# Gated expert outputs accumulated on the scaled residual stream, and the last LayerNorm's weights on VectorE

### What is the reference?

```python
def moe_ffn(h, w_router, b_router, wg, wu, wd):
    ...
    for e in range(N_EXPERTS):
        out = out + combine[:, e:e + 1] * swiglu(t, wg[e], wu[e], wd[e])
    return out.reshape(shape)
...
        f_x = channel_mixer(ln_modulate(x, sh2x, sc2x), l)
        x = ln_affine(ALPHA * x + gt2x * f_x, ln2_g[l], ln2_b[l])
```

### What does the change do?

The residual of the latent tokens is multiplied by ALPHA once, on ScalarE, before the first job. The result of a job is multiplied by the gate on VectorE before it is split (in PSUM for the heavy part, into `y2` for the second part, in `y_l` for the light jobs), and `weigh` adds to `x_res` in place of `f_acc`. After the loops the scatters and spreads use other banks, and the last LayerNorm of each token tile is done as soon as its two halves are weighed, with gain and bias in two fused passes on VectorE.

```diff
+            act.wait_ge(xn_ready, tiles_before[4])
+            act.activation(x_res[:, 2:4, :], x_res[:, 2:4, :], ACT.Copy, scale=ALPHA).then_inc(x_scaled, 1)
+            act.wait_ge(mod_done, mod_at[(1, 11)] + 1)
+            for c in LIGHT:
+                m, wide = LIGHT[c], D // HALVES[c]
+                for i in range(HALVES[c]):
+                    ins = act.activation(gate_l[c][i * m:(i + 1) * m, :],
+                                         gate2[i * m:(i + 1) * m, 1, i * wide:(i + 1) * wide], ACT.Copy)
+            ins.then_inc(x_scaled, 1)
...
-            def outputs_hi(base):
-                act.wait_ge(w_used, base + n_split)
-                act.activation(y_hi[:, :], psum[:, 4:6, :].rearrange("p b n -> p (b n)"), ACT.Copy).then_inc(yhi_ok, 1)
+            def outputs_hi(i):
+                for dh in range(2):
+                    act.wait_ge(y_gated, 2 * i + (dh + 1))
+                    act.activation(y_hi[:, dh * 512:(dh + 1) * 512], psum[:, 4 + dh, :], ACT.Copy).then_inc(yhi_ok, 1)
...
-                outputs_hi(base)
-                act.wait_ge(y_zero, 1 if two else i + 1)
-                act.activation(y2, psum[:, 6, :], ACT.Copy).then_inc(y2_ok, 1)
+                outputs_hi(g)
...
             def weigh(n, src, at, done):
                 t, dh = divmod(n, 2)
-                acc = f_acc[:, t, dh * 512:(dh + 1) * 512]
+                acc = x_res[:, 2 + t, dh * 512:(dh + 1) * 512]
...
-            def outputs_lo(i):
-                dve.wait_ge(yhi_ok, i + 1)
-                low(y_lo[:, :], psum[:, 4:6, :].rearrange("p b n -> p (b n)"), y_hi[:, :]).then_inc(y_dve, 1)
+            def outputs_lo(base, i):
+                dve.wait_ge(w_used, base + n_split)
+                for dh in range(2):
+                    dve.tensor_tensor(psum[:, 4 + dh, :], psum[:, 4 + dh, :], gate2[:, 1, dh * 512:(dh + 1) * 512],
+                                      ALU.mult).then_inc(y_gated, 1)
+                for dh in range(2):
+                    dve.wait_ge(yhi_ok, 2 * i + (dh + 1))
+                    cols = slice(dh * 512, (dh + 1) * 512)
+                    low(y_lo[:, cols], psum[:, 4 + dh, :], y_hi[:, cols]).then_inc(y_dve, 1)
...
-                outputs_lo(g)
+                outputs_lo(base, g)
+                dve.wait_ge(y_zero, 1 if two else i + 1)
+                dve.tensor_tensor(y2, psum[:, 6, :], gate_l["h"], ALU.mult).then_inc(y2_ok, 1)
...
+                        if b == NFC - 1:
+                            ins.then_inc(l_sum_ok[c], 1)
+                            dve.wait_ge(l_sum_ok[c], g + 1)
+                            ins = dve.tensor_tensor(y_l[c], y_l[c], gate_l[c], ALU.mult)
                         ins.then_inc(l_add_ok[c], 1)
...
+            outputs_lo(twos * JOB_CHUNKS + total * BODY[False], total)
+            dve.wait_ge(ln_in, 32 * 4)
             for n in range(4):
                 dve.wait_ge(sc_mm, total * 4 + (n + 1))
-                weigh(n, psum[:, 4 + n, :], total, sc_ok)
+                weigh(n, psum[:, (6, 7, 4, 5)[n], :], total, sc_ok)
                 dve.wait_ge(sc_ok, total * 4 + (n + 1))
                 dve.wait_ge(l_sc_mm["q"], total * 4 + (n + 1))
-                weigh(n, psum[:, 2:4, 0:256], total + twos + total, l_sc_ok["q"])
-
-            dve.wait_ge(l_sc_ok["q"], total * 4 + 4)
-            for t in range(2):
-                for dh in range(2):
-                    residual(2 + t, dh, f_acc[:, t, dh * 512:(dh + 1) * 512], gate2)
-                if t == 0:
-                    dve.wait_ge(ln_in[3], 32)
-                normalise(stats_before[4] + t, x_res[:, 2 + t, :], z_sb[:, t, :], z_scaled)
+                at = 2 if n % 2 == 0 else 0
+                weigh(n, psum[:, at:at + 2, 0:256], total + twos + total, l_sc_ok["q"])
+                if n % 2 == 0:
+                    continue
+
+                t = n // 2
+                dve.wait_ge(l_sc_ok["q"], total * 4 + (n + 1))
+                src, k = x_res[:, 2 + t, :], stats_before[4] + t
+                dve.bn_stats(bn[:, 0, :], src[:, 0:512])
+                link(dve.bn_stats(bn[:, 1, :], src[:, 512:1024]))
+                dve.bn_aggr(ln_mv[:, k % 4, :], bn).then_inc(var_ready, 1)
+                dve.wait_ge(var_ready, k + 1)
+                dve.scalar_tensor_tensor(out=z_sb[:, t, :], in0=src, scalar=ln_mv[:, k % 4, 0:1], in1=ln_last[0],
+                                         op0=ALU.subtract, op1=ALU.mult).then_inc(z_scaled, 1)
+                dve.wait_ge(std_ready, k + 1)
+                link(dve.reciprocal(ln_rstd[:, k % 4:k % 4 + 1], ln_std[:, k % 4:k % 4 + 1]))
+                dve.wait_ge(z_scaled, norms_before[4] + t + 1)
+                dve.scalar_tensor_tensor(out=src, in0=z_sb[:, t, :], scalar=ln_rstd[:, k % 4:k % 4 + 1],
+                                         in1=ln_last[1], op0=ALU.mult, op1=ALU.add).then_inc(x_new, 1)
...
-            for t in range(2):
-                weights_of(4, 2 + t, t)
```

More of the change, by code:

```diff
@@ L481, in build @@
         at[0] = 8192
-        f_acc = part(2 * D).rearrange("p (t n) -> p t n", t=2)
+        gate_l = {"h": part(512), "q": part(256)}
         route_c = part(R_END)
@@ L567, in build @@
         x_in = [sem(f"x_in{t}") for t in range(TT)]
-        ln_in = [sem(f"ln_in{i}") for i in range(4)]
-        route_in = sem("route_in")
+        ln_in = sem("ln_in")
+        route_in = bmod_in
         out_done = sem("out_done")
@@ L615, in build @@
         st_mm, st_ok = sem("st_mm"), sem("st_ok")
+        x_scaled, y_gated = sem("x_scaled"), sem("y_gated")
         y_zero, yhi_ok, y_dve, y2_ok = sem("y_zero"), sem("yhi_ok"), sem("y_dve"), sem("y2_ok")
@@ L624, in build @@
         l_turn_mm, l_at_ok = of_light("l_turn_mm"), of_light("l_at_ok")
-        l_add_ok = of_light("l_add_ok")
+        l_add_ok, l_sum_ok = of_light("l_add_ok"), of_light("l_sum_ok")
         l_st_mm, l_st_ok = of_light("l_st_mm"), of_light("l_st_ok")
@@ L725, in load_ln @@
                     dst = ln_last[a] if i == 3 else ln_rows[:, a, :]
-                    sp.dma_start(dst, v.partition_broadcast(P)).then_inc(ln_in[i], 16)
+                    sp.dma_start(dst, v.partition_broadcast(P)).then_inc(ln_in, 16)
             for n in range(n_static):
@@ L1346, in pair_body @@
                         if n == 0:
-                            pe.wait_ge(y_dve, g + 1)
+                            pe.wait_ge(y_dve, 2 * g + 2)
                             pe.wait_ge(y2_ok, g + 1)
@@ L1451, in _ @@
                 pair_body(False, pe.snap(i + twos), twos, total)
-            pe.wait_ge(y_dve, total + 1)
             pe.wait_ge(st_ok, total + 1)
@@ L1458, in _ @@
             for n in range(4):
[L1459 to L1462, removed]
+                if n < 2:
+                    pe.wait_ge(y_dve, 2 * total + n + 1)
+                scatter(n, (6, 7, 4, 5)[n], False)
+                if n >= 2:
+                    pe.wait_ge(l_sc_ok["q"], total * 4 + n - 1)
+                spread("q", n, (2, 3) if n % 2 == 0 else (0, 1))
         @block.scalar
@@ L1748, in gathered, with pair_body @@
                    .then_inc(xg_act, 1)
-            def outputs_hi(base):
-                act.wait_ge(w_used, base + n_split)
-                act.activation(y_hi[:, :], psum[:, 4:6, :].rearrange("p b n -> p (b n)"), ACT.Copy).then_inc(yhi_ok, 1)
-            def pair_body(two, g, i=None):
+            def outputs_hi(i):
+                for dh in range(2):
+                    act.wait_ge(y_gated, 2 * i + (dh + 1))
+                    act.activation(y_hi[:, dh * 512:(dh + 1) * 512], psum[:, 4 + dh, :], ACT.Copy).then_inc(yhi_ok, 1)
+            def pair_body(two, g):
                 base, turns = in_body(act, two, g, twos)
@@ L1815, in _ @@
             with act.Fori(0, ones) as i:
-                pair_body(False, act.snap(i + twos), i)
-            outputs_hi(twos * JOB_CHUNKS + total * BODY[False])
+                pair_body(False, act.snap(i + twos))
+            outputs_hi(total)
             for t in range(2):
@@ L2089, in add_mixer @@
                     residual(t, 1, psum[:, t - t0[l], :], gate1)
-                dve.wait_ge(ln_in[2 * l], 32)
+                dve.wait_ge(ln_in, 32 * (2 * l + 1))
                 norm_chain(2 * l + 1, add_mixer)
@@ L2136, in _ @@
             dve.memset(need[:, 3:4], 1.0)
-            link(dve.memset(f_acc, 0.0))
-            dve.tensor_copy(sel_slot[:, :, :].rearrange("p t n -> p (t n)"), f_acc[:, 0, 0:2 * P]).then_inc(st_ok, 1)
-            dve.wait_ge(route_in, 32)
+            dve.wait_ge(l_add_ok["q"], 1)
+            dve.tensor_copy(sel_slot[:, :, :].rearrange("p t n -> p (t n)"), y_l["q"]).then_inc(st_ok, 1)
+            dve.wait_ge(route_in, 16 + 32)
             dve.wait_ge(r_mm, 2)
@@ L2243, in weigh, with pair_body @@
                                          in1=acc, op0=ALU.mult, op1=ALU.add).then_inc(done, 1)
-            def outputs_lo(i):
-                dve.wait_ge(yhi_ok, i + 1)
```

(30 more changed lines are left out.)

### What does the profiler show before the change?

How to read it: one execution, slowest core, us unless ns; L and a number is a source line. 1 busy time by engine, 2 the same in 40 slices (tenths; PEclk the granted TensorE clock), 3 DMA queues, 4 the chain that set the end, 5 groups by cost and what they waited for, 6 DMA issues and landing times.

```text
span 2388.3 us, 33461 instructions
## 1 busy us (share of the span) xinstructions
PE 2111.7 (88%) x13205; PEld 1447.7 (61%) x13205; DVE 960.5 (40%) x1437; ACT 733.1 (31%) x1025; POOL 614.1 (26%) x356
## 2 busy tenths in 40 slices
PE   6988899994999999688788499999899999998884
PEld 3444467773877878454577366566565666566663
DVE  2344521355222345534324633334343333344445
ACT  2035532124112233124433032223332223334441
POOL 0012312253122222302234112322222332223332
PEclk8999999996999999799899699999999999999996
DMA  7211024531354423111166168989978989979991
GB/s 264 92 40 36 19 88 159 171 111 30 117 170 142 140 88 100 46 51 36 37 230 227 38 273 352 370 335 420 420 294 331 363 320 421 420 308 400 420 420 58
DMA packets 151425, 499.15 MB, mean 209 GB/s; under 512 B 8268, under 2 KB 71884, under 8 KB 108132
## 3 DMA queue, kind: packets, MB, share of 16 engines
q1 hardware_dynamic: 151268, 496.96, 54.7%
HBM read 495.88 MB, written 1.05 MB: 208 GB/s over the span
## 4 chain that ended last, share of the span: by engine, by line
PE 67%; DVE 9%; issue 8%; DMA 7%; POOL 5%; ACT 2%; POOLq 0%; SPq 0%; DVEq 0%; ACTq 0%
PE psum L789 65%; DMA e_ring<-in_experts 4%; POOL w_lo L2455 3%; DMA e_more<-in_experts 1%; POOL reg_p L2423 1%; PE psum L1019 1%; DVE stat L2020 1%; DVE x_res L1903 1%; DVE reg_q L2013 1%; DMA ring<-in_w_in 1%; DVE stat L1853 1%; DVE reg_r L1902 1%; ACT w_hi L1495 1%; DVE stat L1854 1%; DVE w_lo L1863 0%
## 5 line engine op out<-in xcount | busy, mean ns | idle before, releaser
L2455 POOL TENSOR_TENSOR w_lo<-e_ring,w_hi 128x512 fp32r<-128x512 f32 x92 | 212.0, 2306 | 531.2 <-PE psum L789 277.5
L789 PE MATMUL psum<-e_ring,reg_q 128*32 128x128 f32 (+3 forms) x4320 | 300.6, 330 | 15.4 <-DMA e_ring<-in_experts 5.0
L2388 POOL TENSOR_TENSOR w_lo<-ring,w_hi 128x512 fp32r<-128x512 f32 (+1 forms) x74 | 172.8, 2335 | 544.4 <-ACT w_hi L1495 544.3
L1863 DVE TENSOR_TENSOR w_lo<-ring,w_hi 128x1536 fp32r<-128x1536 f32 (+1 forms) x74 | 127.2, 1722 | 369.1 <-ACT w_hi L1495 369.1
L789 PEld LDWEIGHTS psum<-e_ring,reg_q 128*32 128x32 f32 (+1 forms) x4320 | 180.2, 119 | 124.4 <-issue 70.6
L1495 ACT ACTIVATE w_hi<-ring 128x2048 fp32r<-128x2048 f32 (+1 forms) x74 | 133.0, 1799 | 394.6 <-PE psum L789 107.2
L1765 ACT ACTIVATE w_hi<-e_ring 128x2048 fp32r<-128x2048 f32 x92 | 175.7, 1911 | 218.7 <-DMA e_ring<-in_experts 218.3
L1863 DVE TENSOR_TENSOR w_lo<-e_ring,w_hi 128x1536 fp32r<-128x1536 f32 x92 | 171.1, 1862 | 148.5 <-PE psum L789 104.1
L789 PE MATMUL psum<-reg_q 96*128 96x512 f32 (+4 forms) x300 | 128.7, 557 | 19.1 <-ACT reg_v L1628 10.1
L789 PE MATMUL psum<-h_hi,w_hi 128*128 128x512 f32 x352 | 140.3, 399 | 5.5 <-issue 5.5
L789 PE MATMUL psum<-e_more,reg_q 128*32 128x256 f32 (+3 forms) x1280 | 142.2, 413 | 3.4 <-DMA e_more<-in_experts 3.4
(11 more groups left out here) (291 smaller groups left out, 3846.7 us busy)
## 6 DMA issues: line engine op xcount, KB each, us to landing
e_ring<-in_experts SPq DMA_DIRECT2D x240, 1024.0 KB, 10.1
e_more<-in_experts SPq DMA_DIRECT2D x96, 1024.0 KB, 10.6
ring<-in_w_mod SPq DMA_DIRECT2D x48, 1024.0 KB, 8.0
ring<-in_w_in SPq DMA_DIRECT2D x22, 1024.0 KB, 5.3
ring<-in_w_ff_gate SPq DMA_DIRECT2D x11, 1024.0 KB, 5.3
ring<-in_w_ff_up SPq DMA_DIRECT2D x11, 1024.0 KB, 5.4
ring<-in_w_ff_down SPq DMA_DIRECT2D x10, 1024.0 KB, 4.9
ring<-in_w_ao SPq DMA_DIRECT2D x8, 1024.0 KB, 5.5
```

The costliest lines, as they stand in the source:

```text
L789: ins = pe.matmul(o, lhs, rhs, start=start, stop=stop, **kw)
L1863: return dve.tensor_tensor(dst, src, hi.bitcast(F32), ALU.subtract)
L2388: pool.tensor_tensor(w_lo[:, n % SLOTS, a:size], ring[:, n % SLOTS, a:size], w_hi[:, q % HIS, a:size].bitcast(F32), ALU.subtract).then_inc ...
L2455: pool.tensor_tensor(lo_slot[slot][:, LO_DVE:SLOT], e_slot[slot][:, LO_DVE:SLOT], w_hi[:, (n_split + t) % HIS, LO_DVE:SLOT].bitcast(F32), ...
```

### What were the times without the change?

| what | value |
|---|---|
| time before, median of 3 runs | 2392.97 us (2383.64 to 2404.89) |
| profiled execution | 2390.13 us, span 2388.3 us |
| PE (TensorE) busy | 2111.7 us, 88% |
| DVE (VectorE) busy | 960.5 us, 40% |
| ACT (ScalarE) busy | 733.1 us, 31% |
| POOL (GpSimd) busy | 614.1 us, 26% |
| DMA, HBM read | 495.88 MB, 208 GB/s over the span |

### What was predicted before the run?

Bounds: TensorE at three expert-job starts, then a serial VectorE and GpSimd chain at the end. Products end at 2351.9, store at 2374.2: 14 us saved, 0.5 charged for gating; predicted 2379.5 us, range 2366 to 2393.

### Did it help?

New time over old: 0.9952, so close to no change.

The changed kernel takes 2376.39 us (median of 17 runs, 2366.73 to 2395.68); the kernel before, measured beside it in 17 runs, takes 2387.97 us. The ratio is 0.9952, with a 95% interval of 0.9933 to 0.9970: faster by 0.5%, or 7 to 16 us, and so within 1%.

What follows compares the result with a forecast made beforehand.

Steps and rivals of the forecast that it cites:

- first scatter: Tail start: after two gate products of 0.69 us and half a y_lo pass, it can start near 2354.0, about as before.
- first tile weighed: Tail: the first token tile is weighed by half of TensorE's 9.3 us of scatters and spreads, near 2359.6 us.
- first tile's norm ends: Tail, VectorE: statistics 1.5, two passes of 1.22 and reciprocal 0.2 us, ending near 2363.8.
- second tile weighed: Tail, VectorE: four weighings of 0.75 us behind the first tile's norm, ending at 2366.9.
- second norm ends: Tail, VectorE: the second token tile's norm ends at 2371.1 us, with the store following to 2374.2.
- 14 us from the tail: Saving forecast at the kernel's end, with the store ending at 2374.2 us where the span before ended at 2388.3.
- The fused passes over 1024 columns: Last norms: VectorE passes replacing GpSimd's of about 2.34 us, put at 1.22 us each like the y_lo pass.
- its sum from 2364.76 to 2385.21 us: Tail before, last weighing's end through residual updates, norms and GpSimd's two second-tile passes: 20.4 us, one after the other.
- The first tile's norm in TensorE's shadow: Tail: the first tile's norm moves into the time in which TensorE still spreads the second tile.
- 0.5 us for the gate products at the starts: Job starts: VectorE gets about 2 us more work; 0.5 us charged in all, light jobs' extra products included.
- 3.6 us of slack: Job start: the first chunk's low part was ready at 1392.1 us, TensorE took it at 1395.75; 3.6 us free.
- the feared case: Two later starts lack slack, each stalls TensorE about 5 us at a lower clock; tail gains only 8: 2395 us.

### Why was the prediction right?

**The main cause.** The gain comes from the serial tail, the time from the end of the last down product to the end of the span. It was 36.4 us and is 22.7 us, in both profiles of each kernel; these 13.7 us stand beside 11.6 us between the medians of 17 runs (95% interval of the ratio: 7 to 16 us). With only the gate fold (each job's result is gated and added straight to the scaled residual) the tail was 28.2 us, with only the last norm's gain and bias moved to VectorE, tile by tile, 28.8 us: 8.2 and 7.7 us. Together they would be 15.9, and 13.7 were measured, so the two halves share 2.2 us. The whole times of these two kernels, 5.5 us under the kernel before (from 12 faster to 1 slower) and 11.5 us (6 to 17), hold these gains but are too wide to tell the halves apart.

**What the tail lost, step by step.** The prediction summed rows from the end of the products and gave each point of the chain a time; here they are from that end, in us, beside the trace of the changed kernel.

| point of the chain | predicted | measured |
|---|---|---|
| first scatter | 2.1 | 2.15 |
| first tile weighed | 7.7 | 8.1 |
| first tile's norm ends | 11.9 | 12.3 |
| second tile weighed | 15.0 | 15.3 |
| second norm ends | 19.2 | 19.6 |
| end of the span | 22.3 | 22.7 |

It forecast 14 us from the tail; 13.7 came. The miss of 0.4 us arises before the first tile is weighed and then stays: its last weighing starts at 2372.17 us, 0.5 us after the spread that it takes ends by the trace (2371.68). In the kernel with no gating at the job starts that weighing began 0.1 us after its spread, and the tail was 22.4 us; what makes the difference is not shown. The fused passes over 1024 columns took 1.28 us, where 1.22 had been taken from another pass of that width.

**GpSimd's passes cost more than they seemed.** Before, GpSimd's two passes over the second tile (2.34 us each) were in the chain. Its two over the first tile were also paid for: VectorE's residual updates of the second tile fell beside them and two of four took 2.71 us in place of 0.69, 4.0 us in all. With the last norm's gain and bias on VectorE and the updates kept, the same four updates took 0.69 us each. In the kernel with only the fold, VectorE's statistics, which have one input, stayed at 0.69 us beside a GpSimd pass. The Trainium skill's "SBUF — State Buffer", section "Who interferes with whom", says that a VectorE instruction with two inputs in SBUF contends with a GpSimd instruction that reads SBUF, and that the one that comes second waits. The traces agree with it: each pass of 2.71 us began 0.5 to 0.6 us after a GpSimd pass and ended 0.5 us after that pass had ended. The prediction took the stretched passes away inside its sum from 2364.76 to 2385.21 us and did not name them. Either half of the change removes them, so these 4.0 us are counted in the gain of both. That the halves share 2.2 us and not 4.0 is for the most part in the trace of the kernel with only the fold: there GpSimd starts on the second tile at 2381.39 us, 2.15 us after VectorE has its input ready (2379.24), as it is still busy with the first tile. The other half of the change removes this wait as well, and 4.0 less 2.15 leaves 1.9 us.

**The first tile's norm in TensorE's shadow.** The prediction said that the first norm moves into the time in which TensorE still spreads the second tile. That is so in the timeline, but it is worth little: with the norm moved behind all weighings the tail was 23.8 us, so the order gives 1.1 us of the norm's 4.2. VectorE takes its work in program order, and while it normalises, the second tile's four weighings (3 us) are no longer hidden; the sum had them behind the norm, and so its total was right.

**The starts of the jobs.** The prediction charged 0.5 us for the gate products at the starts and for those of the light jobs, as VectorE's low part of the first chunk had 3.6 us of slack. At the first start that low part began 2.27 us after the first product in the changed kernel and 2.04 us before, so it lost 0.2 us of that slack; TensorE had no idle time between its first product and the second chunk's low products in either. The changed kernel without the gate products at the starts was as fast as with them (11.7 and 11.5 us under the kernel before, each by the ratio); the intervals of both are over 4 us to either side, so these times alone don't exclude a cost of a few us. The traces narrow it: with the clock as low, the first start took 26.60 us with gating and 26.61 and 26.69 without, the second (from the last down product ahead of it) 26.1 to 27.4 with and 26.4 without; at full clock the third took 15.1 and 14.9. That is at most 1.0 us at a start, so 0.5 in all may be too little, but the feared case, stalls of 5 us at the later starts, did not come: TensorE's idle time at the second start was at most 2.8 us, where it was 2.4 us before. ScalarE's scaling of the residual (1.90 us) and its copies of the gate (2.96 us) fell in idle time before the first job, as forecast: ScalarE was then idle for another 19.5 us.

**The clock.** TensorE's granted clock moved the time of single executions by nearly as much as the change: the time from the first product of the first job to the end of the last down product in the changed kernel was 974.1 us in one profile, with 55.9 us at half clock, and 964.6 in another, with 32.8; TensorE was idle for 52.7 and 52.9 us of it. Its first profile ran at a granted clock of 0.76 over the first start, 26.60 us where the kernel before took 20.65; two kernels without gating at the starts did the same (26.6 and 26.7 us), and the changed kernel itself did not in its second profile (22.1 us at 0.93). At the second start all four profiles with gating and one of the four without had 3.4 us at half clock, which cost 1.4 us in that one. What sets these stretches off in one execution and not in another, and whether gating makes the one at the second start more likely, stays open.

**The level.** Predicted 2379.5 us, measured 2376.39. The sum started from three runs of before with a median of 2392.97; 17 runs of it have 2387.97. From its own start 13.5 us were forecast, and 11.6 were measured between the medians of 17 runs. A start 5.0 us too high and a gain 1.9 us too large make the 3.1 us between the two times.

### What carries over to other kernels?

A serial end is summed row by row from the last product, and each row is taken as it is when its engine has no neighbour: passes that are stretched by another engine are part of what the change removes. Work moved ahead in an in-order queue hides only if what it displaces isn't then exposed: here the early norm of 4.2 us gave 1.1. With two executions of one kernel some 10 us apart at different clocks, a gain of 0.5% is read from the stretch of the trace in which it lies, and from many runs.

### What did the runs show of the hardware?

That two VectorE passes of 0.69 us take 2.71 beside GpSimd was in the trace of before, but had not been read. TensorE's granted clock at the same place of the same program was 0.76 in one execution and 0.93 in another, 26.6 and 22.1 us for the same 128 products, with no instruction ahead of them changed.
